# Input scaling and splitting moved from the normalising stage into the recurrent stage, with its jobs in another order

### What does this kernel compute?

```python
def modulate(t, shift, scale):
    return t * (1 + scale) + shift

def lru_coeffs(u, gate_w, gate_b, lam):
    ub = u.reshape(b, l, LRU_BLOCKS, LRU_WIDTH // LRU_BLOCKS)
    pre = jnp.einsum('blki,gkij->gblkj', ub, gate_w.astype(F32)).reshape(2, b, l, LRU_WIDTH)
    pre = pre + gate_b.astype(F32)[:, None, None, :]
    r, i = jax.nn.sigmoid(pre[0]), jax.nn.sigmoid(pre[1])
    log_a = -LRU_C * r * jax.nn.softplus(-lam.astype(F32))
    return jnp.exp(log_a), jnp.sqrt(-jnp.expm1(2.0 * log_a)) * (i * u)

def lru_mixer(...):
    ux = (centred_depthwise_conv(xr_x, conv_w) + conv_b).astype(F32)
    ...
    for d in range(2):          # both directions
        ...
        hc_d = linear_scan(ac, bc, jnp.zeros((batch, LRU_WIDTH), F32))
        hx_d = linear_scan(ax, bx, hc_d[:, -1])
        h_x = h_x + maybe_flip(hx_d, rev)
    out_x = (h_x * jax.nn.gelu(y_x.astype(F32))).astype(y_x.dtype)
```

### What does the change do?

`front` ends with the transposed input unscaled. Scaling, high and low parts are made at the start of `lru`: VectorE scales and makes the even low parts and the low parts of the first two weights, GpSimd the odd ones. The first two x projections run slice by slice, both for each slice. The list of jobs has x2 ahead of the first gates and y0 behind the third pair's; VectorE convolves chunk 2 ahead of unit 0 and chunk 3 ahead of unit 2; ScalarE does each gelu behind the decays; the late rows begin with the third job, three behind each y; ScalarE's queue issues the stores. Left out below: the same lines taken out of `front`'s head (`spans`, names of semaphores).

```diff
@@ -244,10 +238,6 @@
             for r in (0, 2):
                 nc.scalar.copy(rows[32 * r:32 * r + 2, :], ps[32 * r:32 * r + 2, r, :]).then_inc(s_ra, 1)
             evac(NT - 1)
-            for k in range(KD):
-                act.wait_ge(s_mod, 2 * k + 2)
-                for plain_k, high, low, _ in spans(k):
-                    nc.scalar.copy(high, plain_k).then_inc(s_hi, 1)
 
         @block.vector
         def _(dve):
@@ -283,30 +273,6 @@
             dve.wait_ge(s_ed, NT)
             dve.wait_ge(s_ea, NT)
 
-            def low(k):
-                dve.wait_ge(s_hi, 2 * k + 2)
-                for plain_k, high, low_k, _ in spans(k):
-                    op = v.tensor_tensor(low_k, plain_k, high.bitcast(F32), ALU.subtract)
-                op.then_inc(s_ld, 1)
-
-            for k in range(KD + 2):
-                if k < KD:
-                    for plain_k, high, low_k, s in spans(k):
-                        v.tensor_scalar(plain_k, plain_k, core.scale1[:, k, s:s + 1], shift1[:, k, s:s + 1],
-                                        ALU.mult, ALU.add).then_inc(s_mod, 1)
-                if k >= 2 and k - 2 not in LOW_POOL:
-                    low(k - 2)
-            dve.wait_ge(s_ld, KD - len(LOW_POOL))
-
-        @block.gpsimd
-        def _(pool):
-            for k in LOW_POOL:
-                pool.wait_ge(s_hi, 2 * k + 2)
-                for plain_k, high, low_k, _ in spans(k):
-                    op = nc.gpsimd.tensor_tensor(low_k, plain_k, high.bitcast(F32), ALU.subtract)
-                op.then_inc(s_lp, 1)
-            pool.wait_ge(s_lp, len(LOW_POOL))
-
 
 def three(nc, out, a, b, first, last):
 
@@ -370,6 +336,7 @@
     s_ri, s_et, s_sq, s_iu, s_unit, s_mul = (core.sem("lru_" + n) for n in
                                              ("sigmoids", "exp_tanh", "roots", "input_gated", "unit_done", "gated"))
     s_out = [core.sem(f"lru_stored{i}") for i in range(2)]
+    s_mod, s_hi, s_ld, s_lp, s_wld = (core.sem("hT_" + n) for n in ("modulated", "high", "low_dve", "low_pool", "first_w_low"))
     flat = ps[:].rearrange("p b n -> p (b n)")
     with ExitStack() as ctx:
         def sb(name, shape, dt=F32):
@@ -393,13 +360,15 @@
         conv_w = core.c("lconv").rearrange("p (c j) -> p c j", j=4)
         late_view = io["w_ada"][:, 2 * D:].rearrange("(k p) (r n) -> p k r n", p=P, r=4)
 
-        JOBS = [("x", 0), ("x", 1), ("g", 0), ("g", 1), ("x", 2), ("g", 2), ("g", 3), ("x", 3), ("y", 0), ("g", 4), ("g", 5),
-                ("y", 1), ("g", 6), ("g", 7), ("y", 2), ("y", 3)]
-        LATE = dict(x=2, g=2, y=4)
+        JOBS = [("x", 0), ("x", 1), ("x", 2), ("g", 0), ("g", 1), ("g", 2), ("g", 3), ("x", 3), ("g", 4), ("g", 5), ("y", 0),
+                ("g", 6), ("g", 7), ("y", 1), ("y", 2), ("y", 3)]
+        LATE = dict(x=2, g=2, y=3)
         NLATE = 4 * KD
 
         def late_after(i):
-            before = sum(LATE[kind] for kind, _ in JOBS[:i])
+            if i < 2:
+                return range(0)
+            before = sum(LATE[kind] for kind, _ in JOBS[2:i])
             return range(min(before, NLATE), min(before + LATE[JOBS[i][0]], NLATE))
 
         def chunk(kind, c):
@@ -414,6 +383,10 @@
 
         def bank_of(kind, c, g=0):
             return 1536 * (SLOTS.index((kind, c, g)) % 2)
+
+        def spans(k):
+            return ((core.ctx_plain[:, k, :], core.ctx_high[:, k, :], core.ctx_low[:, k, :], 1),
+                    (core.x_plain[:, k, :], core.x_high[:, k, :], core.x_low[:, k, :], 0))
 
         def u_of(c):
             return (u[:, c % 2, 0:CTX], u[:, c % 2, CTX + 3:CTX + 3 + SEQ])
@@ -430,10 +403,6 @@
                 if m >= 2:
                     sp.wait_ge(s_lm, m - 1)
                 sp.dma_start(late_w[:, m % 2], late_view[:, k, :, 256 * q:256 * q + 256]).then_inc(s_lw[m % 2], 16)
-
-            def store(c):
-                sp.wait_ge(s_mul, c + 1)
-                sp.dma_start(core.gy_dram[:, c, :], hs[:, c % 2, CTX:]).then_inc(s_out[c % 2], 16)
             load(0)
             load(1)
             sp.dma_start(lgw[:].rearrange("p d g c n -> p (d g c n)"), io["lgw"]).then_inc(s_lgw, 16)
@@ -447,9 +416,6 @@
                 for m in late_after(i):
                     if m + 2 < NLATE:
                         load_late(m + 2)
-                if kind == "y" and c >= 1:
-                    store(c - 1)
-            store(C5 - 1)
             for b in range(2):
                 sp.wait_ge(s_out[b], 16 * C5 // 2)
 
@@ -461,6 +427,12 @@
                 g.memset(xr[:, b, 2 + CTX:5 + CTX], 0.0)
                 g.memset(xr[:, b, PADDED - 1:PADDED], 0.0).then_inc(s_pad, 1)
 
+            def hidden_low(k):
+                pool.wait_ge(s_hi, 2 * k + 2)
+                for plain_k, high, low_k, _ in spans(k):
+                    op = g.tensor_tensor(low_k, plain_k, high.bitcast(F32), ALU.subtract)
+                op.then_inc(s_lp, 1)
+
             def low(j):
                 pool.wait_ge(s_wh, j + 1)
                 g.tensor_tensor(wl[j % 2][:], w[j % 2][:], wh[:, j % 2].bitcast(F32), ALU.subtract).then_inc(s_wl, 1)
@@ -473,15 +445,15 @@
                     op = g.tensor_tensor(I[:, d, at:at + num], I[:, d, at:at + num], a, ALU.mult)
                 op.then_inc(s_iu, 1)
 
-            low(0)
-            low(1)
+            for k in range(1, KD, 2):
+                hidden_low(k)
             low(2)
+            low(3)
             input_gated(0)
             input_gated(1)
-            low(3)
+            low(4)
             input_gated(2)
             input_gated(3)
-            low(4)
             low(5)
             input_gated(4)
             input_gated(5)
@@ -506,7 +478,7 @@
 
             def project(kind, c):
                 j = chunk(kind, c)
-                pe.wait_ge(s_wl, j + 1)
+                pe.wait_ge(s_wl, j - 1)
                 freed(kind, c, 0)
                 for k in range(KD):
                     for t0, n, at in PIECES if kind == "x" else PIECES[1:]:
@@ -514,6 +486,18 @@
                         mm = three(nc, flat[:, o:o + n], (wh[:, j % 2, k, :], wl[j % 2][:, k, :]), core.h(k, t0, n),
                                    k == 0, k == KD - 1)
                 mm.then_inc(s_mx if kind == "x" else s_my, 1)
+
+            def first_two():
+                for k in range(KD):
+                    pe.wait_ge(s_lp if k % 2 else s_ld, k // 2 + 1)
+                    for j in range(2):
+                        if k == 0:
+                            pe.wait_ge(s_wld, j + 1)
+                        for t0, n, at in PIECES:
+                            o = bank_of("x", j) + at
+                            mm = three(nc, flat[:, o:o + n], (wh[:, j, k, :], wl[j][:, k, :]), core.h(k, t0, n), k == 0, k == KD - 1)
+                        if k == KD - 1:
+                            mm.then_inc(s_mx, 1)
 
             def gates(n):
                 c, d = divmod(n, 2)
@@ -538,9 +522,11 @@
                 mm.then_inc(s_lm, 1)
 
             for i, (kind, c) in enumerate(JOBS):
-                if kind == "g":
+                if i == 0:
+                    first_two()
+                elif kind == "g":
                     gates(c)
-                else:
+                elif i > 1:
                     project(kind, c)
                 for m in late_after(i):
                     late(m)
@@ -591,42 +577,73 @@
                 o = bank_of("y", c)
                 nc.scalar.activation(gy[:], flat[:, o + 512:o + 1536], ACT.Gelu_apprx_tanh).then_inc(s_gy, 1)
 
+            def store(c):
+                act.wait_ge(s_mul, c + 1)
+                act.dma_start(core.gy_dram[:, c, :], hs[:, c % 2, CTX:]).then_inc(s_out[c % 2], 16)
+
             nc.scalar.activation(par[:, 0, :], core.c("lam"), ACT.Abs).then_inc(s_ez, 1)
             act.wait_ge(s_ez, 1)
             nc.scalar.activation(par[:, 1, :], par[:, 0, :], ACT.Exp, scale=-1.0).then_inc(s_ez, 1)
-            high(0)
-            high(1)
+            for k in range(KD):
+                act.wait_ge(s_mod, 2 * k + 2)
+                for plain_k, hid_high, low_k, _ in spans(k):
+                    nc.scalar.copy(hid_high, plain_k).then_inc(s_hi, 1)
+                if 1 <= k <= 2:
+                    high(k - 1)
             keep_x(0)
             keep_x(1)
             high(2)
+            high(3)
+            keep_x(2)
             sigmoids(0)
             sigmoids(1)
-            high(3)
             decays(0)
-            keep_x(2)
-            high(4)
             sigmoids(2)
             sigmoids(3)
+            high(4)
             decays(1)
             keep_x(3)
             high(5)
-            gelu(0)
             sigmoids(4)
             sigmoids(5)
+            decays(2)
+            gelu(0)
             high(6)
-            decays(2)
-            gelu(1)
+            store(0)
             sigmoids(6)
             sigmoids(7)
+            decays(3)
+            gelu(1)
             high(7)
-            decays(3)
+            store(1)
             gelu(2)
+            store(2)
```

(34 more changed lines are left out.)

### Where does the old version spend its time?

How to read it: one execution, slowest core, us unless ns; L and a number is a source line. 1 busy time by engine, 2 the same in 40 slices (tenths; PEclk the granted TensorE clock), 3 DMA queues, 4 the chain that set the end, 5 groups by cost and what they waited for, 6 DMA issues and landing times. The chain is left out here.

```text
span 2970.5 us, 42155 instructions
## 1 busy us (share of the span) xinstructions
PE 2607.8 (88%) x17230; PEld 2070.8 (70%) x17230; DVE 1863.1 (63%) x1806; ACT 1396.0 (47%) x1383; POOL 1404.6 (47%) x589
## 2 busy tenths in 40 slices
PE   2975978899799999899698962999999999999998
PEld 1653856588576777677576752887888888888886
DVE  5455556466132333323544456799999999999997
ACT  4353245354222222222343331776666676676664
POOL 2221258412222222332244003977777777777775
PEclk7987989899899999999899975999999999999999
DMA  5432000123311222221363233999999999999995
GB/s 209 137 121 88 29 1 1 37 61 111 126 62 68 72 72 72 74 88 44 130 232 118 93 149 137 378 373 376 370 375 374 374 376 371 377 370 371 376 373 195
DMA packets 102920, 576.42 MB, mean 194 GB/s; under 512 B 9973, under 2 KB 45941, under 8 KB 74618
## 3 DMA queue, kind: packets, MB, share of 16 engines
q1 hardware_dynamic: 95290, 537.70, 47.7%
q0 software_dynamic: 4608, 16.78, 2.3%
q10 hardware_dynamic: 2880, 19.92, 1.7%
HBM read 530.85 MB, written 43.52 MB: 193 GB/s over the span
## 5 line engine op out<-in xcount | busy, mean ns | idle before, releaser
L2490 DVE TENSOR_TENSOR moe_w_low<-moe_w,moe_w_high_sb 128x3072 fp32r<-128x3072 f32 x189 | 910.7, 4830 | 93.0 <-ACT moe_w_high_sb L2443 93.0
L2335 POOL TENSOR_TENSOR moe_w_low<-moe_w,moe_w_high_sb 128x1024 fp32r<-128x1024 f32 (+1 forms) x192 | 769.4, 4066 | 398.9 <-ACT moe_w_high_sb L2443 397.5
L2443 ACT CAST moe_w_high_sb<-moe_w 128x4096 fp32r<-128x4096 f32 x192 | 699.2, 3642 | 157.4 <-PE ps L2364 144.8
L2364 PE MATMUL ps<-moe_w_high_sb,moe_xT_high 128*128 128x512 f32 x1024 | 404.8, 395 | 24.0 <-POOL moe_w_low L2335 19.8
L2364 PE MATMUL ps<-moe_w_high_sb,moe_xT_low 128*128 128x512 f32 x1024 | 399.9, 391 | 0.0
L2364 PE MATMUL ps<-moe_w_low,moe_xT_high 128*128 128x512 f32 x1024 | 399.7, 390 | 0.0
L2364 PEld LDWEIGHTS ps<-moe_w_high_sb,moe_xT_high 128*128 128x128 f32 x1024 | 192.9, 188 | 72.8 <-POOL moe_w_low L2335 31.2
L2364 PEld LDWEIGHTS ps<-moe_w_high_sb,moe_xT_low 128*128 128x128 f32 x1024 | 192.8, 188 | 40.8
L2364 PEld LDWEIGHTS ps<-moe_w_low,moe_xT_high 128*128 128x128 f32 x1024 | 193.0, 188 | 38.8
L2364 PE MATMUL ps<-moe_w_high_sb,moe_hiddenT_high 128*128 128x512 f32 x512 | 203.7, 398 | 0.0
L2364 PE MATMUL ps<-moe_w_high_sb,moe_hiddenT_low 128*128 128x512 f32 x512 | 199.7, 390 | 0.0
(11 more groups left out here) (382 smaller groups left out, 5387.7 us busy)
## 6 DMA issues: line engine op xcount, KB each, us to landing
moe_w<-w_experts SPq DMA_DIRECT2D x192, 2048.0 KB, 9.8
late_w_sb<-w_ada SPq DMA_DIRECT2D x32, 512.0 KB, 4.7
gdns_tiles<-gdn_tiles ACTq DMA_DIRECT2D x16, 1024.0 KB, 5.8
gate_logits<-gain_and_affinities SPq DMA_DIRECT2D x48, 256.0 KB, 2.1
mix_w_branch<-w_mix SPq DMA_DIRECT2D x16, 768.0 KB, 6.9
mix_sigmoids<-gate_logits SPq DMA_DIRECT2D x16, 768.0 KB, 4.3
w_ada_sb<-w_ada SPq DMA_DIRECT2D x8, 1024.0 KB, 12.4
gdn_w_in<-w_cols SPq DMA_DIRECT2D x16, 512.0 KB, 4.2
```

The costliest lines, as they stand in the source:

```text
L2335: g.tensor_tensor(wl[j % RING][:, a:], w[j % RING][:, a:], wh[:, j % SPLIT, a:].bitcast(F32), ALU.subtract).then_inc(s_lop, 1)
L2364: mm = nc.tensor.matmul(out, lhs(a, k), rhs(b, k), start=(first and n == 0 and m == 0), stop=(last and n == len(ks) - 1 and m == 2))
L2443: nc.scalar.copy(wh[:, j % SPLIT, :], w[j % RING][:]).then_inc(s_hi, 1)
L2490: v.tensor_tensor(wl[j % RING][:, 0:DVE_COLS], w[j % RING][:, 0:DVE_COLS], wh[:, j % SPLIT, 0:DVE_COLS].bitcast(F32), ALU.subtract).then_i ...
```

### How fast was the old version?

| what | us |
|---|---|
| device time, median of 3 runs (lowest, highest) | 2971.63 (2966.91, 2971.78) |
| the profiled execution, its own time | 2972.25 |
| its span | 2970.5 |
| TensorE busy, share of the span | 2607.8, 88% |
| first scaling of the input on VectorE (L295) starts | 44.8 |
| last hidden low part on VectorE (L289) ends | 66.5 |
| units 0 and 1 (first recurrences), from and to | 133.3, 153.4 |
| unit 3, 5, 7 done (end of L671) | 185.3, 246.1, 281.7 |
| last product of the stage (L676) ends | 285.2 |
| wait of unit 4's scan for a store (L664) | 11.2 |
| one convolution (L645 and three of L647) | 5.7 |
| first attention weight rounded on ScalarE (L817) starts | 293.1 |

### What was predicted before the run?

The kernel was taken as one in-order run of stages, bound by the recurrent stage's end: near 307 against 285.2, 21 us later, taken as 19. That gave 2991 us, range 2978 to 3001.

### What happened to the run time?

New time over old: 1.0109, so slower.

The changed kernel takes 3002.43 us (2999.59 to 3004.32, 4 runs), the kernel before 2970.49 us beside it. The ratio is 1.0109 (95% interval 1.0091 to 1.0126): 32 us slower, where 19 were forecast, and just above the range.

A forecast was written before the change was run, and what follows sets the result against it.

The forecast's parts named there:

- The head start isn't passed on: Start of recurrent stage: first two projections done near 90 instead of 109, first recurrence still at 135.5 against 133.3.
- Units 2 to 5: Middle of the stage: fourth convolution ahead of recurrences 2 and 3, that pair ends near 201, third pair 238.
- The 37 us for units 4 and 5: Third pair of recurrences: waits for the gelu of y0, placed behind its decays; 37 us, ending at 238.
- The 11.2 us wait of unit 4 for a store: Third pair of recurrences: an 11.2 us wait for a store in the kernel before, which the change mends.
- The tail on TensorE: Stage end: y projections 13.7 + 11 + 11 us, nine late rows, about three 4 us loads, until near 288.
- the expected end of the stage: Late rows' sum before the last recurrence, and what follows, take 18.3 us: stage ends near 307, against 285.2.
- 2 us off its own sum: Whole stage: a hand chain tends to overlap less than the chip, so 19 us later was taken instead of 21.
- The other side: Recurrent stage: second and third pair 32 us each, late loads hide, end at 278, 2964 us; faster by over 0.2%: 0.07.

### Why was the prediction right in direction and missed in size?

The change starts the first two x projections of the recurrent stage early, reorders the jobs behind them, and leaves the last nine of 32 "late rows" (products of modulation weights streamed from HBM) behind the last three y projections. The kernel went from 2970.5 to 3002.4 us, 32 us slower. The forecast was 2991 us, with 3001 as its upper bound.

**Main cause.** Nine late rows stand behind the y projections at the end of the stage, and VectorE adds up all late rows before the last of its eight recurrences, unit 7. In the changed kernel it waited 29.9 us there for TensorE, where before it had waited for nothing. With those nine rows moved among earlier jobs and nothing else altered, the time was 2973.95 us, ratio 1.0006 (0.9996 to 1.0016), against 1.0109: the whole loss was gone. With only the sum moved behind everything else, 15.6 us of it went. The rest there was TensorE's own queue, y projections with late rows between them. The nine come from the job list: before, all 32 rows were multiplied by the last gate job; now the first two jobs have none (four fewer), the first y has three instead of four, and the second y with its rows stands behind the gates (four more).

**The head start isn't passed on: right.** It was said that the first two projections would be done near 90 us (measured 91.5, before 109.0) and that the first recurrence, unit 0, would still start near 135.5 (136.1, before 133.3), as the third projection was put ahead of the gates. With that projection, its copy and its convolution put back, unit 0 started at 122.4. Part of the close agreement is luck: the third projection was done at 113.5 and not 111, and the stretch behind it took 22.5 us and not 24.3.

**Units 2 to 5: right.** The fourth convolution in front of unit 2 was to bring unit 3's end to 201 and unit 5's to 238; they were 200.8 and 240.2. Here too errors cancelled: unit 1 ended 1.4 us sooner than said and the fourth projection took 15.9 us and not 17, but the convolution took 7.6 us and not 5.7, and the pair behind it 20.5 and not 20.2. The 37 us for units 4 and 5 had been given without its terms; they took 39.4. With the nine rows moved, putting the convolution back as well started unit 2 at 166.8 instead of 180.4. The 11.2 us wait of unit 4 for a store was gone, as said. Unit 5 was 5.9 us sooner than in the kernel before, so the loss arises wholly behind it: from unit 5 to the end of the stage 39.1 us before, 75.3 after.

**The tail on TensorE: mechanism right, size too small.** This is the step that failed. The forecast gave the three y projections 35.7 us and the nine late rows "about three exposed loads of 4 us", and let the rows be done near 288. From 239.6 (unit 5 at 238 and the 1.5 us that TensorE took behind it before) that is 48.4 us, 12.7 of them for the rows. Measured were 55.1 us, from 241.7 to 296.8.

- The rows' own multiplication was left out. The 12.7 us are the three waits and 0.7 us. The waits were sized well, 4.7, 3.2 and 3.2 us, 11.1 in all; but the three groups of rows took 16.7 us, so 5.6 us went to the multiplying itself, some of it at half clock.
- The projections took 38.4 us, not 35.7. The forecast took full pace for the second and third, 11 us each, as the last one before had run without a gap in front. Behind a wait for a late load TensorE came back at half clock (a matmul 0.63 us in the trace, against 0.39), and they took 13.1 and 12.7 us; the first took 12.6, not 13.7. With the nine rows moved all three followed each other from 243.7 to 276.6, 32.9 us.
- It began 2.1 us late, as unit 5 did.

That is 8.8 us of the 9.2 between the expected end of the stage, 288 + 18.3 = 306.3, and the measured 315.5; the sum and what follows took 18.7 us and not 18.3. The forecast then also took 2 us off its own sum, since a hand chain tends to overlap less than the chip does. Here nothing of the kind showed: up to unit 5 the chain was within 2.2 us, and behind it too short.

The Trainium skill, page "DMA: Bandwidth & Descriptors", section "Anatomy of one DMA — SWDGE (gpsimd) path", fits a transfer that GpSimd issues as 2.0 us plus its bytes over 436 GB/s; an estimate for 512 KB by that page is 3.2 us. The late loads are not of that kind, so no run here tests the fit: they go through SyncE's queue, and landed 3.5 us after their issue at best, 4.7 in the median, 8.1 at most:

```profile
DMA to landing us min/median/max: 3.5/4.7/8.1
```

**The other side.** The way to a faster kernel was put at 7 us, if the pairs took 32 us each and the late loads hid. The change doesn't have what that needs: its units 2 and 3 were done 46.7 us after the pair before, units 4 and 5 39.4. With the fourth convolution and the third projection put back and the nine rows moved, the kernel took 2964.45 us, 0.9970 of the time before; that this is the 2964 of the forecast is luck, as the loads did not hide. With all but two late loads left out as well, which leaves the kernel without weights that it needs, it took 2945.34 us, 0.9912 of the time before, and even there units 2 and 3 were done 35.2 us after the pair before and units 4 and 5 40.0, not 32. So a head start was there to be had; job order and the waits for row loads gave most of it back.

### What carries over to other kernels?

Work that fills gaps must end before the gaps do: counted per job, it can slide behind the last ones, and whoever waits for all of it then waits for the end of the queue. Look for the in-order wait on "all done" (here one sum ahead of an unrelated recurrence) whenever a count or an order changes. A head start is worth what the next serial link keeps of it; follow it job by job up to the first wait that stands where it stood. And a filler whose operand is loaded into two buffers is no free filler: here a third row in a row waited 3.2 to 4.7 us for its load, and TensorE came back from it at half clock. Price the filler's own work too, not only its waits.

### What did the runs show of the hardware?

Behind a wait of 3.2 us TensorE was at half clock, 1.2 of 2.4 GHz. Ahead of it, a matmul of 512 columns started every 0.23 us, back from it every 0.43 us (the last matmuls of the second of the three y projections at the end at 273.31, 273.53 and 273.76, the first of the third at 279.37, 279.80 and 280.23). The granted clock was 0.86 of full speed from 274 to 286, and 1.00 from 256 to 268 in the run with the nine rows moved, where the y projections follow each other. Behind the wait of 4.7 us it was 0.55 from 258 to 263.

VectorE's scaling of 128x1024 elements took 0.81 us alone and 2.83 us while GpSimd subtracted in SBUF (GpSimd's row 51.54 to 53.93), in this profile as in the one before; two more scalings and the first step of a convolution took 2.5 to 3.0 us beside a GpSimd operation. The lines of the first case:

```profile
50.91 0.82 DVE L641 TENSOR_SCALAR hT_ctx<-hT_ctx,scale,mods 128x256 f32<-128x256 f32 x1
51.65 2.83 DVE L641 TENSOR_SCALAR hT_x<-hT_x,scale,mods 128x1024 f32<-128x1024 f32 x1
54.40 0.40 DVE L641 TENSOR_SCALAR hT_ctx<-hT_ctx,scale,mods 128x256 f32<-128x256 f32 x1
54.72 0.80 DVE L641 TENSOR_SCALAR hT_x<-hT_x,scale,mods 128x1024 f32<-128x1024 f32 x1
```

The Trainium skill, page "GPSIMD Engine Reference", section "8. Key points", says that GpSimd shares its SBUF interfaces with VectorE and that they contend where VectorE is in a two-port mode or reads two SBUF inputs. The trace agrees as far as the slowdown goes, 2.83 us against 0.80; it doesn't name the mode in which the scaling ran.

An addition on one partition (1x1024, four of them in 4.96 us) takes as long as one on 128 partitions (128x1024 in 1.23 us), so the four rows' sum costs the path 5 us for 4096 numbers.
